# Attention steps of a two-layer kernel on TensorE: the product with the values moved ahead of the transpositions and one chunk further behind

**Trace summary.** How to read it: one execution, slowest core, us unless ns; L and a number is a source line. 1 busy time by engine, 2 the same in 40 slices (tenths; PEclk the granted TensorE clock), 3 DMA queues, 4 the chain that set the end, 5 groups by cost and what they waited for, 6 DMA issues and landing times. The chain is left out here.

```text
span 3106.8 us, 44237 instructions
## 1 busy us (share of the span) xinstructions
PE 2954.3 (95%) x16734; PEld 2560.6 (82%) x16734; DVE 1629.1 (52%) x2846; ACT 932.2 (30%) x1453; POOL 254.7 (8%) x270
## 2 busy tenths in 40 slices
PE   7999999989988899999999899999998989899999
PEld 3888888878978778888888788888876979778887
DVE  4665366453468736652664566345335468543333
ACT  3221121222368722211222222111213268532221
POOL 1300000012213300000000000000002124100000
PEclk9999999989999999999999999999999999999999
DMA  7533243212100222432432234233222201223332
GB/s 243 126 116 109 81 123 119 83 52 56 46 13 9 61 70 88 128 97 66 133 113 85 68 115 135 61 97 113 68 59 61 74 13 25 80 77 105 89 97 92
DMA packets 414120, 267.71 MB, mean 86 GB/s; under 512 B 12085, under 2 KB 404057, under 8 KB 414009
## 3 DMA queue, kind: packets, MB, share of 16 engines
q1 hardware_dynamic: 409176, 257.34, 27.9%
q0 software_dynamic: 2752, 4.66, 0.9%
q10 hardware_dynamic: 2080, 4.19, 0.4%
HBM read 256.13 MB, written 6.68 MB: 85 GB/s over the span
## 5 line engine op out<-in xcount | busy, mean ns | idle before, releaser
L410 PE MATMUL pair<-h_hi,w_hi 128*128 128x512 f32 x2912 | 1029.0, 353 | 48.4 <-DVE h_lo L533 23.8
L411 PE MATMUL pair<-h_lo,w_hi 128*128 128x512 f32 x2912 | 962.1, 349 | 0.0
L414 PE MATMUL pair<-h_hi,w_lo 128*128 128x512 f32 x2912 | 819.0, 349 | 0.0
L410 PEld LDWEIGHTS pair<-h_hi,w_hi 128*128 128x128 f32 x2912 | 554.3, 190 | 183.0 <-issue 47.1
L411 PEld LDWEIGHTS pair<-h_lo,w_hi 128*128 128x128 f32 x2912 | 555.0, 191 | 73.3
L384 DVE TENSOR_TENSOR w_lo<-w_raw,w_hi 128x1024 fp32r<-128x1024 f32 (+1 forms) x276 | 362.7, 1315 | 304.3 <-ACT w_hi L377 297.7
L377 ACT ACTIVATE w_hi<-w_raw 128x1024 fp32r<-128x1024 f32 (+1 forms) x276 | 307.7, 1115 | 615.2 <-PE pair L414 590.2
L414 PEld LDWEIGHTS pair<-h_hi,w_lo 128*128 128x128 f32 x2912 | 471.2, 192 | 19.5
L410 PE MATMUL pair<-s_hi,w_hi 128*128 128x512 f32 x1232 | 426.6, 346 | 0.0
L411 PE MATMUL pair<-s_lo,w_hi 128*128 128x512 f32 x1232 | 400.6, 344 | 0.0
L651 DVE SCALAR_TENSOR_TENSOR mod_acc<-mod_raw,cs,mod_acc 128x256 f32<-128x256 f32 x896 | 365.3, 479 | 0.0
(11 more groups left out here) (219 smaller groups left out, 3200.2 us busy)
## 6 DMA issues: line engine op xcount, KB each, us to landing
mod_raw<-in_w_mod SPq DMA_DIRECT2D x64, 1024.0 KB, 5.0
w_raw<-in_w_ffn_gate SPq DMA_DIRECT2D x88, 512.0 KB, 3.8
w_raw<-in_w_ffn_up SPq DMA_DIRECT2D x88, 512.0 KB, 3.8
w_raw<-in_w_ffn_down SPq DMA_DIRECT2D x64, 704.0 KB, 4.6
w_raw<-in_w_in SPq DMA_DIRECT2D x32, 512.0 KB, 3.9
w_raw<-in_w_out SPq DMA_DIRECT2D x12, 512.0 KB, 4.1
w_raw<-in_w_q_up SPq DMA_DIRECT2D x8, 576.0 KB, 4.1
mod_first<-in_w_mod ACTq DMA_DIRECT2D x2, 2048.0 KB, 12.6
```

Source lines behind the costliest of these rows:

```text
L410: eng.matmul(dst, wh, rh, start=first, stop=False)
L411: eng.matmul(dst, wh, rl, start=False, stop=False)
L414: last = eng.matmul(dst, wl, rh, start=False, stop=end)
```

**Timings so far.**

| | value |
|---|---|
| median of 3 runs | 3109.45 us (3109.28 to 3113.17) |
| profiled execution, its own time | 3108.31 us |
| span of the profiled execution | 3106.8 us |
| TensorE matmul busy | 2954.3 us, 95% of the span |
| VectorE busy | 1629.1 us, 52% |
| ScalarE busy | 932.2 us, 30% |

**Computes.**

```python
def attend(q, k, v, scale):
    s = jnp.einsum('bqhd,bkhd->bhqk', q, k).astype(jnp.float32) * scale
    p = jax.nn.softmax(s, axis=-1).astype(v.dtype)
    return jnp.einsum('bhqk,bkhd->bqhd', p, v)
...
    ya_x = blocked_attention(qa_x, jnp.concatenate([ka_c, ka_x], axis=1),
                             jnp.concatenate([va_c, va_x], axis=1), MLA_SCALE).reshape(B, S, MLA_WIDTH)
...
    if not need_ctx:
        return out_x, None
    ya_c = attend(qa_c, ka_c, va_c, MLA_SCALE).reshape(B, C, MLA_WIDTH)
```

**Modification.** On TensorE the order within a step goes from scores, transpositions, values to scores, values, transpositions. The values of a pair of chunks start at step 2b+5, where it was 2b+4. ScalarE's copy of a finished pair moves from odd to even steps and VectorE's add and multiply from even to odd steps, each one step later. No instruction is added or taken away but for the step count of the loops.

```diff
@@ attention_pe
-            for s in range(n + 4):
+            for s in range(n + 5):
                 if s < n:
...
                     last.then_inc(a_s, 1)
-                if 2 <= s < n + 2:
-                    c = s - 2
-                    keys = chunk_info(l, c)[4]
-                    eng.wait_ge(a_exp, c0 + c + 1)
-                    for part, (a, b) in enumerate(PARTS):
-                        if a < keys[0][0]:
-                            continue
-                        if part == 0:
-                            wait_if(eng, a_latent_lo, latent_parts(l, c))
-                        else:
-                            wait_if(eng, a_ptl, c0 + c)
-                        for k in range(a // P, b // P):
-                            last = eng.transpose(pmid[:, k * P:(k + 1) * P], prob[:, c % 3, k * P:(k + 1) * P], ident[:, :])
-                        last.then_inc((a_latent_t, a_t)[part], 1)
-                if s >= 4:
-                    b, part = (s - 4) // 2, s % 2
+                if s >= 5:
+                    b, part = (s - 5) // 2, (s - 5) % 2
...
                     if part:
                         last.then_inc(a_pv, 1)
+                if 2 <= s < n + 2:
+                    c = s - 2
...
+                        last.then_inc((a_latent_t, a_t)[part], 1)
@@ attention_act
-            for s in range(n + 5):
+            for s in range(n + 6):
...
-                if s >= 5 and s % 2 and s < n + 4:
-                    b = (s - 5) // 2
+                if s >= 6 and s % 2 == 0 and s < n + 5:
+                    b = (s - 6) // 2
@@ attention_dve
-            for s in range(n + 5):
+            for s in range(n + 6):
...
-                if s >= 6 and s % 2 == 0:
-                    b = (s - 6) // 2
+                if s >= 7 and s % 2:
+                    b = (s - 7) // 2
```

More of the change, by code:

```diff
@@ L1661, in attention_pe @@
                         last.then_inc(a_pv, 1)
+                if 2 <= s < n + 2:
+                    c = s - 2
+                    keys = chunk_info(l, c)[4]
+                    eng.wait_ge(a_exp, c0 + c + 1)
+                    for part, (a, b) in enumerate(PARTS):
+                        if a < keys[0][0]:
+                            continue
+                        if part == 0:
+                            wait_if(eng, a_latent_lo, latent_parts(l, c))
+                        else:
+                            wait_if(eng, a_ptl, c0 + c)
+                        for k in range(a // P, b // P):
+                            last = eng.transpose(pmid[:, k * P:(k + 1) * P], prob[:, c % 3, k * P:(k + 1) * P], ident[:, :])
+                        last.then_inc((a_latent_t, a_t)[part], 1)
         def attention_split_hi(eng, l, g, which=slice(None)):
```

**Forecast.** The prediction took TensorE to bound the attention, with at most about 18 us of waits to be had. Its terms, 3.1 + 2 - 1, gave some 4 us less: 3105.5 us, range 3097 to 3114 us.

**Outcome.** About level: a run takes 0.18% more time than it did.

Over 20 runs of each kernel the changed one took 3117.77 us (median, 3107.42 to 3122.6) and the one before 3110.72 us (3107.49 to 3117.04); the ratio is 1.0018, with a 95% interval of 1.0011 to 1.0025. It is slower by about 0.2%: 5.6 us by the ratio, 7.05 us between the medians. Measured again on another chip, 12 runs against 23, the ratio was 1.0006 (0.9995 to 1.0018), so there the loss isn't clear of zero. The profiled execution of the changed kernel took 3121.38 us, with a span of 3119.8 us. That is 13.0 us above the span before, more than the medians show, and 4.0 us of it stand ahead of the first attention step, where both kernels are the same. So the traces are compared stage by stage.

What follows compares the result with a forecast made beforehand.

Steps and rivals of the forecast that it cites:

- The sign: Whole kernel: some 4 us less; faster by over 0.2% 0.36, within 0.2% 0.43, slower by over 0.2% 0.21.
- waiting for the exponential, 3.1 us: Layer 0 transpositions: half a product ahead gives ScalarE's exponential longer, so most of TensorE's 3.1 us wait goes.
- some 2 us of waits for the subtraction: Layer 0 transpositions: of 4 us where VectorE had other work ahead of the subtraction, perhaps half goes; counted as 2 us.
- the wait at the short step: Layer 0, context scores meeting context values: 0.76 us per head remains, about 9 us of 13.4 over 12 heads.
- the 1.1 us at the transpositions: Layer 1, without context chunks: TensorE loses 1.1 us waiting at its transpositions.
- The term of 1 us: Later transpositions hold ScalarE's exponential and scores two steps on, above all layer 1 with next-head splits: 1 us against.
- The prediction's strongest way to the other side: Exponential last before scores at 24 head changes, finishing delaying subtraction on 12 heads, 0.3 us each: about 11 against 5, 3115 us.

**Why the prediction was wrong.**

The main cause of the measured loss: the change moves the transpositions behind a half product on TensorE, ScalarE copies their result before it does anything else in the step, and the splits that make the next neighbourhood head ready stand behind that copy. The one that TensorE waits for last, that of the next values, starts 0.97 and 1.34 us later at two head changes of layer 1, and the heads in which it stands are 0.93 and 1.31 us longer, at full clock: Pool comes later behind it, and TensorE waits longer at the first scores of the next head: 1.98 us for 1.05 at one of these head changes and 2.99 us for 1.66 at the other. Behind these longer waits the granted clock of TensorE fell, which by the estimate below cost more than the waits did. Four heads of layer 1 (the last latent-attention head and the first three neighbourhood heads) took 56.99 us for 50.25, and the first three neighbourhood heads of layer 0 took 52.20 us for 50.20. With those splits moved to the front of ScalarE's step the changed kernel took 3100.71 us, where the kernel before took 3114.47 us on that chip, and the same four heads took 45.35 us, at full clock; with the same move the kernel before took 3101.33 us, so the difference between the two orders was gone.

The time. The forecast was 3105.5 us, 4 us less, in a range of 3097 to 3114 us; measured were 3117.77 us against 3110.72 us. The sign was wrong.

The gain. It was said that the later transpositions would free TensorE from waiting for the exponential, 3.1 us, and from some 2 us of waits for the subtraction. The mechanism was there, and smaller: these waits of layer 0 fell by 1.5 us in all, from 17.4 to 15.9 us, those for the exponential from 3.1 to 2.2 us. The latent-attention heads got 2.39 us shorter in layer 0 and 1.24 us in layer 1, together 3.6 us. It was also said that the wait at the short step, where context scores meet context values, would stay, since between two transpositions the same work lies before and after. It stayed, and grew from 0.76 us to 1.17 or 0.89 us.

The step that failed. The prediction put 1 us against the change for the later exponential and splits, and of the waits of layer 1 it counted only the 1.1 us at the transpositions. The view that gives these 1.1 us also had TensorE waiting 7.7 us at the first scores of heads there, 2.7 us of it for Pool and 1.6 us with no releaser named, which the timeline puts behind the stacking transfers. Those waits were already on the path that sets the end, so what delays the split that they wait for last is paid in full there. The term of 1 us measured 8.7 us (2.00 in layer 0, 6.74 in layer 1): about 3.2 us of longer waiting and, by the estimate below, about 5.5 us of a lower clock behind it. The prediction's strongest way to the other side looked at head changes, but for the exponential and not for the splits, at 0.3 us for each of 24; the latent-attention heads paid nothing, and the four heads of layer 1 from 0.9 to 2.7 us each.

The clock. The prediction had no term for it. In the changed kernel the granted clock was 0.88 and 0.79 over the two neighbourhood heads behind the waits of 1.98 and 2.99 us, in both traces; in the kernel before, with waits of 1.05 and 1.66 us there, it was 1.00. In the first of these heads, from 1.6 us behind the wait on, matmuls of 256 columns started 0.21 us apart in place of 0.12 us, the lower of the two levels, 1.2 GHz for 2.4. The size of it: these two heads were 1.81 and 2.69 us longer, and TensorE's busy time over the same 80 matmul records grew by 1.62 and 2.66 us. With ScalarE's copy of a finished pair moved to the end of the step the wait ahead of the first was 1.45 us, the clock stayed at 1.00, and that head took 12.26 us for 13.84 and 11.26 us of matmuls for 12.86. So the clock makes about 4.3 of the 6.74 us of layer 1. In layer 0 it makes about 1.3 of the 2.00 us: the stretch behind a wait of 4.22 us took 15.45 us at a clock of 0.89, where it took 14.17 us at 1.00 behind one of 2.08 us. Both are estimates from the busy times and lengths. Without the clock, by the same estimate, the gain of 3.6 us and the longer waits of 3.2 us would have been about level, so it was the clock that turned the result into a loss. The Trainium skill, "TensorE: Matmul & The Clock Gate", Part 1, says that the gate follows how busy the engine has recently been and that its ratio takes only two values; the trace agrees on the two values, with matmuls 0.21 or 0.12 us apart except at the two changes from one to the other (0.18 and 0.15 us).

The parity. The finishing of a pair moved to the steps in which heads begin and put ScalarE's copy, 0.38 us, ahead of the splits. Moving only that copy out of the way gave back 2.9 of the 6.7 us in the four heads (54.12 us) and 1.95 us of the time, part of it through the clock: it took back 0.45 of the 0.97 us by which the values' split was late at one head change and 0.53 of 1.34 us at the other. It is a lesser part of the same cause, since what counts is when the splits run. VectorE's add and multiply changed parity too, and were not put back alone.

What stays open: the profiled changed kernel was 4.0 us late before its first attention step, and that start varied from 888.5 to 897.0 us over eight traces whose work up to there is the same; it was not traced to a cause. In layer 0 TensorE waited 4.22 us for the subtraction of a bias table, 2.08 us before, but the wait ended only 0.72 us later, counted from the first scores of the first neighbourhood head: in the kernel before TensorE came to it later, behind a wait of 1.90 us and 3.6 us at a granted clock of 0.53. Pool does that table right behind three other subtractions and the values' split, for which ScalarE starts 0.75 us later (26.60 us for 25.85 after the same scores), so it hangs on a ScalarE split in the same way. It was only tested together with the others: with all these splits moved forward, the three heads took 46.93 us. Why the clock fell behind some waits of about 2 us and not behind others stays open as well.

**What to carry to other kernels.**

When an instruction is moved later on the busiest engine, follow everything that stands behind its consumer in the other engines' fixed orders, preparation of the next stage above all; a wait for that preparation that is already on the path turns each microsecond of delay into one of time, and here into more, since the clock fell behind it. To tell the two apart, compare the busiest engine's busy time over the same instructions: where it grew, its clock was lower; where only the length grew, it waited. Add up an engine's waits in a stage over all its lines, not only at the line that the change touches. Work that a long chain hangs on belongs at the front of its engine's step: here that move gave 0.45%, more than either order of TensorE was worth.

**What the runs showed of the hardware.**

A wait of TensorE can cost more than itself: behind waits of 1.98 and 2.99 us in layer 1 the granted clock fell (0.88 and 0.79 over the next head), behind waits of 1.05 and 1.66 us at the same places in the kernel before it did not. Busy time alone shows it too: the same 80 matmul records of one head took 12.88 us for 11.26. But the length of a single wait doesn't settle it: in layer 0 the clock stayed at 1.00 behind waits of 2.08 us (kernel before), 2.69 us (old order put back, values one chunk further behind) and 2.75 us (new order alone), and it fell to 0.53 behind one of 1.90 us (kernel before).

ScalarE did not pass a waiting copy: in the changed kernel it sat idle 3.37 us ahead of the copy to `pt_hi`, while the keys' split behind it needed nothing more from TensorE than scores already finished. The Trainium skill, "PSUM — Partial Sum Buffer", section "Engine vs sequencer instructions", says that ScalarE's queue is strict FIFO; the trace agrees.
